# A mixture-of-experts stage: the residual added by TensorE inside the experts' down blocks, and one expert's weights loaded ahead

## The chip, the core and the metric

One core of a Trainium2 chip runs the whole program in one launch. The engines named here are TensorE (PE: matmuls, and PEld for its weight loads), VectorE (DVE), ScalarE (ACT), GpSimd (POOL) and SyncE (SP), which each run their own list of instructions and wait on semaphores; transfers between HBM and the on-chip memory are asked for by SyncE, ScalarE and GpSimd and run on 16 DMA engines. The metric is device time in microseconds; less is better.

## The reference, cut to what matters

A decoder trunk of two layers on 512 rows of 1024 numbers. Each layer is a mixer (not touched by the change) and then a mixture of experts with a residual:

```
ALPHA = (2 * DEPTH) ** 0.25
for layer in range(DEPTH):
    mix = even_mixer(...) if layer % 2 == 0 else odd_mixer(...)
    h = layer_norm(ALPHA * h + mix, ln_g[layer, 0], ln_b[layer, 0])
    ffn = moe_ffn(h, router_w, router_bias, w_gate[layer], w_up[layer], w_down[layer])
    h = layer_norm(ALPHA * h + ffn, ln_g[layer, 1], ln_b[layer, 1])

def expert_block(args):
    xb, e = args
    return (jax.nn.silu(xb @ w_gate[e]) * (xb @ w_up[e])) @ w_down[e]
```

There are 32 experts of width 256. Each row goes to two of them, and its two gate values are divided by their sum, so they add up to one. All arithmetic is float32.

## The kernel before, in words

**Blocks.** The 1024 (row, expert) places are sorted by expert into blocks of 64 rows. Two blocks with different experts form a pair and share the 128 partitions. Pairs 0 to 9 take experts 0 and 1, 2 and 3, ... 18 and 19 by number; further pairs come from a table in a loop of six per turn (`TRIP`), one turn here, so 16 pairs per layer.

**One pair on TensorE**, in this order: `gate_up` (L1893: 16 float32 matmuls, 512 columns each, into bank 2), `turn` for the next pair (L1882: the gathered rows `xg` are transposed into banks 0 and 1), `hidden_t` (L1902: two transposes of the product `hh` into bank 4), `down` (L1916: 8 matmuls, into banks 5 and 6). Beside it ScalarE makes `sg` (silu of the gate half, L839), then copies its half of the next turned rows with gain and bias into `xgt` (L831), then copies the turned hidden rows into `htt` (L844), which `down` waits for, and at last its half of the result into `yt` (L849). VectorE makes `hh` (L1372), its half of `xgt` (L1364) and of `yt` (L1377). GpSimd gathers the rows of a later pair from `h_rows` and scatters `yt` to `y_rows`. `h_rows` holds the normalised rows without gain and bias; these come in with `xgt`.

**Weights.** One pair needs six transfers of 1 MB. There are three buffers (`wgu` and `wd`, slots 0 to 2), so pairs 0 to 2 are loaded ahead. The gate and up weights of pair q + 3 are asked for by SyncE when `gate_up` of pair q is done (`gu_done`), and the down weights by ScalarE (or, in the loop, SyncE) when `down` of pair q is done. Expert 7's down weights have a place of their own, `wdx`, loaded ahead (L434).

**Residual and tail.** During pairs 1 to 4 VectorE multiplies h by ALPHA times gain and adds ALPHA times bias (L1389, L1390, with the vectors in `lnab`). After the last scatter the tail reads both results of each row (`y2`), and per tile of 128 rows adds them with their gates: the left half on VectorE (`add_left`, L1411, two steps), the right half on TensorE (L1958 with diagonals of the gates, and L1960, `ident` with h, for the residual). Statistics and the next layer follow.

Of the kernel before, what the change touches and what calls it, by code (L numbers as in the profile page):

```python
# [62 lines left out]
def trunk(nc, x, w_in_even, i_bias, f_bias, conv_w, conv_b, mlstm_norm_g, ret_norm_g, w_out_even,  # L63
# [6 lines left out]
    P = 128  # L70
# [8 lines left out]
    B = 64  # L79
# [17 lines left out]
    with ctx:  # L97
# [18 lines left out]
        lnab = Zone(4 * KB, 8 * KB).take("lnab", [P, 2, D], f32)  # L116
# [10 lines left out]
        dist = const.take("dist", [P, T], f32)  # L127
        mask = const.take("mask", [P, P], f32)
# [26 lines left out]
        wdx = Zone(const.at, 8 * KB).take("wdx", [P, 2, D], f32)  # L155
# [8 lines left out]
        h = Zone(BASE + 18 * KB, 16 * KB).take("h", [P, NT, D], f32)  # L164
        z = Zone(BASE + 18 * KB, 16 * KB)
# [66 lines left out]
        xgt = z.take("xgt", [P, KT, P], f32)  # L232
# [108 lines left out]
        wdx_in = [sem(f"extra_down_in{l}") for l in range(2)]  # L341
# [15 lines left out]
        h_scaled = sem("h_scaled")  # L357
# [50 lines left out]
        def _(sp):  # L408
# [13 lines left out]
            def load_ln(n):  # L422
                if n == 1 or n == 3:
                    sp.wait_ge(h_scaled, n // 2 + 1)
                    sp.wait_ge(dn_done[n // 2], 4)
                if n == 2:
                    sp.wait_ge(ln_in, 2 * 32)
                for i, w in enumerate((ln_g, ln_b)):
                    sp.dma_start((lngb if n % 2 else lnab)[:, i, :], w[n // 2, n % 2:n % 2 + 1, :].to_broadcast([P, D]))\
                      .then_inc(ln_in, 16)  # L430

            def load_extra_down(l):
                sp.wait_ge(xg_in[l][2], 16)
                sp.dma_start(wdx[:, :, :].rearrange("p k n -> p (k n)"),  # L434
                             w_down[l][7:8].rearrange("a (p k) n -> p (a k n)", p=P)).then_inc(wdx_in[l], 16)
# [32 lines left out]
            def expert_weights(l):  # L468
                for q in range(3, NFIX):
                    sp.wait_ge(gu_done[l], q - 2)  # L470
                    load_gate_up(l, q % 3, (2 * q, 2 * q + 1))
                sp.wait_ge(blk_ready, l + 1)
                iters = sp.value_load(ni[0:1, 0:1], min_val=1, max_val=3)
                with sp.Fori(0, iters) as it:
                    for j in range(TRIP):
                        e = [sp.value_load(be[0:1, ds(2 * TRIP * it + (2 * j + b), 1)], min_val=0, max_val=E - 1)
                             for b in range(2)]
                        load_pair(l, (NFIX + j) % 3, e, TRIP * it + (NFIX + j))
                if l == 0:
# [3 lines left out]
                load_ln(2 * l + 1)  # L483
# [10 lines left out]
            load_ln(0)  # L494
# [20 lines left out]
            load_extra_down(0)  # L515
# [3 lines left out]
            for m in range(2, 18):  # L519
                sp.wait_ge(w_lo, U_ODD + m + 1)  # L520
                odd_unit(m)
                if m == 8:
                    load_ln(2)
# [10 lines left out]
            load_extra_down(1)  # L534
# [138 lines left out]
        def _(act):  # L673
# [150 lines left out]
            def experts(l):  # L824

                def keep_rows(q):
                    act.wait_ge(xg_tr[l], q + 1)
                    if not isinstance(q, int) or q:
                        act.wait_ge(gu_done[l], q)
                    for k in range(4):  # L830
                        ins = act.activation(xgt[:, k, :], bank[0][:, k * P:(k + 1) * P], ACT.Identity,  # L831
                                             scale=lnt[:, l, 0, k:k + 1], bias=lnt[:, l, 1, k:k + 1])
                    ins.then_inc(xgt_a[l], 1)

                def pair(q, par, first):
                    act.wait_ge(gu_done[l], q + 1)
                    if not first:
                        act.wait_ge(hh_ready[l], q)
                    act.activation(sg[:, :], bank[2][:, 0:F], ACT.Silu).then_inc(sg_ready[l], 1)  # L839
                    keep_rows(q + 1)  # L840
                    act.wait_ge(ht_tr[l], q + 1)
                    if not first:
                        act.wait_ge(dn_done[l], q)
                    act.activation(htt[:, :, :], bank[4][:, 0:2 * P].rearrange("p (k t) -> p k t", t=P),  # L844
                                   ACT.Copy).then_inc(ht_sb[l], 1)
                    act.wait_ge(dn_done[l], q + 1)
# [5 lines left out]
                keep_rows(0)  # L852
                for q in range(NFIX):
                    pair(q, q % 2, q == 0)
                    if q + 3 < NFIX:
                        s = q % 3
                        for b in range(2 if q else 1):
# [114 lines left out]
        def _(dve):  # L972
# [275 lines left out]
            def layer_norm():  # L1248
# [4 lines left out]
                dve.wait_ge(ln_in, 32 * 4)  # L1253
# [103 lines left out]
            def experts(l):  # L1357

                def keep_rows(q):
                    dve.wait_ge(xg_tr[l], q + 1)  # L1360
                    if not isinstance(q, int) or q:
                        dve.wait_ge(gu_done[l], q)
                    for k in range(4, 8):
                        ins = dve.tensor_scalar(xgt[:, k, :], bank[1][:, (k - 4) * P:(k - 3) * P], lnt[:, l, 0, k:k + 1],  # L1364
# [3 lines left out]
                def pair(q, first):  # L1368
# [4 lines left out]
                    keep_rows(q + 1)  # L1373
# [5 lines left out]
                keep_rows(0)  # L1379
                for q in range(NFIX):  # L1380
                    pair(q, q == 0)
# [3 lines left out]
                    if 1 <= q <= NT:  # L1385
                        t = q - 1
                        dve.wait_ge(rows_out, 16 * NT * (l + 1))
                        dve.wait_ge(ln_in, 32 * (2 * l + 1))
                        link(dve.scalar_tensor_tensor(h[:, t, :], h[:, t, :], ALPHA, lnab[:, 0, :], ALU.mult, ALU.mult))  # L1389
                        ins = dve.scalar_tensor_tensor(h[:, t, :], lnab[:, 1, :], ALPHA, h[:, t, :], ALU.mult, ALU.add)  # L1390
                        if q == NT:
                            ins.then_inc(h_scaled, 1)
                iters = dve.value_load(ni[0:1, 0:1], min_val=1, max_val=3)
                with dve.Fori(0, iters) as it:
                    for j in range(TRIP):
                        par = (NFIX + j) % 2
                        pair(TRIP * it + (NFIX + j), False)
# [39 lines left out]
            def turn_and_split():  # L1437
                dve.wait_ge(h_scaled, 1)
# [10 lines left out]
            def gain_and_bias():  # L1449
                dve.wait_ge(xt_tr, KT)  # L1450
                dve.wait_ge(ln_in, 2 * 32)
# [7 lines left out]
            route(0)  # L1459
            experts(0)  # L1460
# [143 lines left out]
            dve.wait_ge(h_scaled, 2)  # L1604
# [7 lines left out]
        def _(pe):  # L1612
# [257 lines left out]
            def experts(l):  # L1870
# [15 lines left out]
                def gate_up(q, s, first):  # L1886
# [4 lines left out]
                    for k in range(KT):  # L1891
                        for b in range(2):
                            ins = pe.matmul(bank[2][B * b:B * (b + 1), :], xgt[:, k, B * b:B * (b + 1)],  # L1893
                                            wgu[s][:, b, :, k, :], start=(k == 0), stop=(k == KT - 1))
# [10 lines left out]
                def down(q, s, first, extra=False):  # L1905
                    pe.wait_ge(ht_sb[l], q + 1)
                    if first:
                        pe.wait_ge(tb_ready, l + 1)
                    else:
                        pe.wait_ge(ya_ready[l], q)  # L1910
                        pe.wait_ge(yd_ready[l], q)
                    for n in range(2):
# [10 lines left out]
                for q in range(NFIX):  # L1923
                    s, n = q % 3, (q + 1) % 3
                    pe.wait_ge(wgu_in[l][s], 64 * (q // 3 + 1))
                    gate_up(q, s, q == 0)
# [3 lines left out]
                    pe.wait_ge(wd_in[l][s], 32 * (q // 3 + 1) - (16 if q >= 3 and s == 0 else 0))  # L1930
                    if q == 3:
                        pe.wait_ge(wdx_in[l], 16)
                    down(q, s, q == 0, q == 3)
                pe.wait_ge(blk_ready, l + 1)
                iters = pe.value_load(ni[0:1, 0:1], min_val=1, max_val=3)
                with pe.Fori(0, iters) as it:
                    for j in range(TRIP):
                        q, q0 = TRIP * it + (NFIX + j), NFIX + j
                        s, n = q0 % 3, (q0 + 1) % 3
                        pe.wait_ge(wgu_in[l][s], (TRIP // 3 * 64) * it + 64 * (q0 // 3 + 1))  # L1940
                        gate_up(q, s, False)
# [3 lines left out]
                        pe.wait_ge(wd_in[l][s], (TRIP // 3 * 32) * it + 32 * (q0 // 3 + 1) - (0 if s else 16))  # L1945
                        down(q, s, False)
# [3 lines left out]
            def right_halves(l):  # L1950
# [3 lines left out]
                pe.wait_ge(h_scaled, l + 1)  # L1954
                for t in range(NT):
                    pe.wait_ge(y2_in[t], 16 * (l + 1))
                    for c in range(2):
                        pe.matmul(bank[4 + t][:, :], dga[:, t, c, :], y2[t][:, c * D + C:(c + 1) * D],  # L1958
                                  start=(c == 0), stop=False)
                    pe.matmul(bank[4 + t][:, :], ident[:, :], h[:, t, C:D], start=False, stop=True).then_inc(right_ready, 1)  # L1960
# [218 lines left out]
```

## Time and profile before

| what | us |
|---|---|
| median of three runs (1183.59 to 1186.3) | 1185.07 |
| the profiled execution, whole | 1183.87 |
| its span | 1182.1 |
| TensorE busy in the span | 1026.6 |
| VectorE busy | 496.6 |
| ScalarE busy | 292.1 |

Durations and positions are read from the profiled execution; its span starts at 0, and what lies around the span is 1.8 us. A busy share is an average over stages: in the expert stages (about 320 to 556 us and 907 to 1143 us) the transfers run at their highest rate, elsewhere they do not.

### The profile page before, as it was taken

To read this page: it belongs to the slowest core of one execution; us is meant where nothing else is said; L and a number is where in the kernel's file an instruction comes from. 1 tells how busy PE (TensorE), PEld (TensorE's weight loads), DVE (VectorE), ACT (ScalarE), POOL (GpSimd) and SP (SyncE) were. 2 spreads that over 40 slices of the span, in tenths; PEclk is the share of its full clock that TensorE was granted. 3 is DMA by queue.
4 is the path that set the end of the run, shared out by engine and by line. 5 is a ranking of instruction groups with operands and counts; after the bars stand their busy time and mean duration, and the time that the engine had idled before them with its cause. 6 is when DMAs were issued, how large, how long until landed. Compare 5 with 4: busy or idle time off the path is not lost.

```text
span 1182.1 us, 14606 instructions
## 1 busy us (share of the span) xinstructions
PE 1026.6 (87%) x5590; PEld 678.1 (57%) x5590; DVE 496.6 (42%) x1269; ACT 292.1 (25%) x508; POOL 107.7 (9%) x161
## 2 busy tenths in 40 slices
PE   7999999998388878876899999999984888788863
PEld 6878888887233323332498987888871343243321
DVE  3862575556623211113756444426566232121118
ACT  3343223223111111213222332323331122122110
POOL 5000000000202111111000000000002111111110
PEclk8989999999699999999999999999996999999987
DMA  8345333287679999996522422221495899999944
GB/s 210 101 72 107 72 72 107 72 317 292 254 319 420 424 425 423 426 424 259 214 72 72 143 72 72 73 72 37 190 372 217 349 424 423 424 424 425 424 170 175
DMA packets 73158, 284.85 MB, mean 241 GB/s; under 512 B 10940, under 2 KB 27340, under 8 KB 47488
## 3 DMA queue, kind: packets, MB, share of 16 engines
q1 hardware_dynamic: 57520, 234.90, 52.6%
q10 hardware_dynamic: 4896, 31.46, 6.4%
q0 software_dynamic: 10672, 17.55, 4.2%
q8 instruction: 45, 0.74, 0.2%
q14 instruction: 25, 0.20, 0.0%
HBM read 280.72 MB, written 23.07 MB: 257 GB/s over the span
## 4 chain that ended last, share of the span: by engine, by line
PE 65%; DMA 14%; DVE 7%; SPq 7%; issue 4%; ACT 3%; ACTq 0%; POOLq 0%; DVEq 0%; POOL 0%
PE bank L1691 15%; PE bank L2018 14%; PE bank L1893 12%; DMA wgu<-in_w_up 11%; PE bank L1916 5%; SPq L440 4%; SPq L445 2%; PE bank L2053 2%; PE bank L1709 2%; PE bank L1882 2%; PE bank L2086 2%; PE bank L1795 2%; PE bank L1780 1%; PE bank L1718 1%; PE bank L1985 1%
## 5 line engine op out<-in xcount | busy, mean ns | idle before, releaser
L1893 PE MATMUL bank<-wgu,xgt 128*64 128x512 f32 x1024 | 235.7, 613 | 22.8 <-DMA wgu<-in_w_up 19.3
L1893 PEld LDWEIGHTS bank<-wgu,xgt 128*64 128x64 f32 x1024 | 86.6, 142 | 167.2 <-issue 155.2
L1916 PE MATMUL bank<-wd,htt 128*64 128x512 f32 x496 | 116.8, 597 | 50.0 <-issue 48.4
L984 DVE TENSOR_TENSOR wl<-raw,wh 128x2048 fp32r<-128x2048 f32 x37 | 84.8, 2291 | 133.6 <-ACT wh L684 133.5
L684 ACT ACTIVATE wh<-raw 128x2048 fp32r<-128x2048 f32 x37 | 70.8, 1913 | 154.9 <-PE bank L1691 99.7
L1372 DVE TENSOR_TENSOR hh<-sg,bank 128x256 f32<-128x256 f32 x32 | 13.5, 421 | 225.3 <-ACT sg L839 225.3
L1916 PEld LDWEIGHTS bank<-wd,htt 128*64 128x64 f32 x496 | 39.8, 136 | 104.5 <-issue 104.5
L1377 DVE COPY yt<-bank 128x512 f32<-128x512 f32 x32 | 22.1, 691 | 135.2 <-PE bank L1916 135.2
L831 ACT ACTIVATE xgt<-bank,lnt 128x128 f32<-128x128 f32 x136 | 51.1, 456 | 67.5 <-PE bank L1882 67.5
L839 ACT ACTIVATE sg<-bank 128x256 f32<-128x256 f32 x32 | 12.3, 384 | 215.7 <-PE bank L1893 215.7
L2018 PE MATMUL bank<-xt_hi,wh 128*128 128x512 f32 x160 | 63.4, 397 | 0.6 <-DVE qg L1504 0.6
L2018 PE MATMUL bank<-xt_lo,wh 128*128 128x512 f32 x160 | 62.3, 390 | 0.0
L2018 PE MATMUL bank<-xt_hi,wl 128*128 128x512 f32 x160 | 62.3, 389 | 0.0
L1691 PE MATMUL bank<-xt_hi,wh 128*128 128x512 f32 x128 | 53.2, 415 | 2.8 <-DVE xt_lo L979 2.8
L1882 PEld LDWEIGHTS bank<-ident,xg 128*128 128x128 f32 x272 | 34.1, 195 | 37.4 <-issue 26.0
L849 ACT ACTIVATE yt<-bank 128x512 f32<-128x512 f32 x32 | 19.1, 597 | 137.1 <-PE bank L1916 109.8
L1364 DVE TENSOR_SCALAR xgt<-bank,lnt 128x128 f32<-128x128 f32 x136 | 46.4, 403 | 13.5 <-PE bank L1882 13.4
L1691 PE MATMUL bank<-xt_hi,wl 128*128 128x512 f32 x128 | 52.0, 406 | 0.0
L1691 PE MATMUL bank<-xt_lo,wh 128*128 128x512 f32 x128 | 51.8, 405 | 0.0
L1882 PE MATMUL bank<-ident,xg 128*128 128x128 f32 x272 | 41.0, 296 | 11.1 <-DMA xg<-h_rows,tok 11.1
L1691 PE MATMUL bank<-wh,xt_hi 128*128 128x512 f32 x128 | 50.5, 395 | 0.0
L1691 PE MATMUL bank<-wh,xt_lo 128*128 128x512 f32 x128 | 49.9, 390 | 0.0
(352 smaller groups left out, 1715.1 us busy)
## 6 DMA issues: line engine op xcount, KB each, us to landing
wgu<-in_w_gate SPq DMA_DIRECT2D x64, 1024.0 KB, 20.2
wgu<-in_w_up SPq DMA_DIRECT2D x64, 1024.0 KB, 22.8
wd<-in_w_down SPq DMA_DIRECT2D x36, 1024.0 KB, 24.6
wd<-in_w_down ACTq DMA_DIRECT2D x26, 1024.0 KB, 10.3
raw<-in_w_in_even SPq DMA_DIRECT2D x15, 1024.0 KB, 7.9
raw<-in_w_in_odd SPq DMA_DIRECT2D x28, 512.0 KB, 4.4
y<-y_rows SPq DMA_DIRECT2D x8, 1024.0 KB, 8.4
h<-in_x SPq DMA_DIRECT2D x8, 512.0 KB, 4.9
```

The costliest lines, as they stand in the source:

```text
L440: sp.dma_start(wgu[s][:, b, i, :, :].rearrange("p k f -> p (k f)"), w[l][ds(e, 1)].rearrange("a (p k) f -> p (a k f)", p=P)).then_inc(wgu_ ...
L445: sp.dma_start(wd[s][:, b, :, :].rearrange("p k n -> p (k n)"), w_down[l][ds(e, 1)].rearrange("a (p k) n -> p (a k n)", p=P)).then_inc(wd_ ...
L684: act.activation(wh[slot][:, :, :], raw_of(u, slot)[:, :, :], ACT.Copy).then_inc(w_hi, 1)
L831: ins = act.activation(xgt[:, k, :], bank[0][:, k * P:(k + 1) * P], ACT.Identity, scale=lnt[:, l, 0, k:k + 1], bias=lnt[:, l, 1, k:k + 1])
L984: dve.tensor_tensor(wl[slot][:, :, :], raw_of(u, slot)[:, :, :], wh[slot][:, :, :], ALU.subtract)\
L1364: ins = dve.tensor_scalar(xgt[:, k, :], bank[1][:, (k - 4) * P:(k - 3) * P], lnt[:, l, 0, k:k + 1], lnt[:, l, 1, k:k + 1], ALU.mult, ALU.add)
L1691: ins = pe.matmul(bank[i][:, :], a, b, start=(k == 0 and n == 0), stop=(k == 7 and n == 2))
L1709: ins = pe.matmul(bank[4 * c + i][:, :], yp[:, kk, i * P:(i + 1) * P], wp[c][:, kk, :], start=(kk == 0 and n == 0), stop=False)
L1882: ins = pe.transpose(bank[k // 4][:, (k % 4) * P:(k % 4 + 1) * P], xg[s][:, k:D:KT], ident[:, :])
L1893: ins = pe.matmul(bank[2][B * b:B * (b + 1), :], xgt[:, k, B * b:B * (b + 1)], wgu[s][:, b, :, k, :], start=(k == 0), stop=(k == KT - 1))
L1916: ins = pe.matmul(bank[5 + n][B * b:B * (b + 1), :], htt[:, k, B * b:B * (b + 1)], w[:, n * 512:(n + 1) * 512], start=(k == 0), stop=(k == 1))
L2018: ins = pe.matmul(bank[i][:, :], a, b, start=(k == 0 and n == 0), stop=(k == 7 and n == 2))
```

## The change

Each expert's result now has ALPHA times its input row added before it leaves TensorE. `residual` multiplies the turned rows `xgt`, which hold gain and bias, by `aident` (ALPHA on the diagonal) into banks 5 and 6, ahead of `down`, which then adds to them. As a row's two gates add up to one, the two results weighted by them hold ALPHA times h once. `xgt` has two buffers, since the residual reads it after the next rows are turned. ScalarE copies `htt` ahead of the next `xgt`. The scalings of h, the loads of `lnab` and the matmul with h in the tail are gone; `add_left` starts with a plain multiply.

The places of h (16 KB per partition, as `wgx`) and of `lnab` (as `wdx0`) take the weights of expert 6, the first of the fourth pair, ahead: its down weights behind those of the first three pairs, its gate and up weights when h is stored and turned. Pair 3 then asks for expert 7's gate and up alone.

```
-        lnab = Zone(4 * KB, 8 * KB).take("lnab", [P, 2, D], f32)
+        spare = Zone(4 * KB, 12 * KB)
+        wdx = [spare.take("wdx0", [P, 2, D], f32)]
+        xgt = [spare.take("xgt1", [P, KT, P], f32)]
...
+        wgx = Zone(BASE + 18 * KB, 16 * KB).take("wgx", [P, 2, KT, F], f32)
...
-            def load_extra_down(l):
+            def load_extra(l):
+
+                def down(e):
+                    sp.dma_start(wdx[e - 6][:, :, :].rearrange("p k n -> p (k n)"),
+                                 w_down[l][e:e + 1].rearrange("a (p k) n -> p (a k n)", p=P)).then_inc(wdx_in[l], 16)
+
+                down(6)
+                sp.wait_ge(rows_out, 16 * NT * (l + 1))
+                sp.wait_ge(rt_ps, NT * (l + 1))
+                for i, w in enumerate((w_gate, w_up)):
+                    sp.dma_start(wgx[:, i, :, :].rearrange("p k f -> p (k f)"),
+                                 w[l][6:7].rearrange("a (p k) f -> p (a k f)", p=P)).then_inc(wgx_in[l], 16)
                 sp.wait_ge(xg_in[l][2], 16)
...
+                down(7)
...
                 for q in range(3, NFIX):
                     sp.wait_ge(gu_done[l], q - 2)
-                    load_gate_up(l, q % 3, (2 * q, 2 * q + 1))
+                    if q == 3:
+                        load_gate_up(l, 0, (7,), at=1)
+                    else:
+                        load_gate_up(l, q % 3, (2 * q, 2 * q + 1))
...
                     act.activation(sg[:, :], bank[2][:, 0:F], ACT.Silu).then_inc(sg_ready[l], 1)
-                    keep_rows(q + 1)
                     act.wait_ge(ht_tr[l], q + 1)
...
                                    ACT.Copy).then_inc(ht_sb[l], 1)
+                    keep_rows(q + 1, 1 - par)
                     act.wait_ge(dn_done[l], q + 1)
...
-                    if 1 <= q <= NT:
-                        t = q - 1
-                        dve.wait_ge(rows_out, 16 * NT * (l + 1))
-                        dve.wait_ge(ln_in, 32 * (2 * l + 1))
-                        link(dve.scalar_tensor_tensor(h[:, t, :], h[:, t, :], ALPHA, lnab[:, 0, :], ALU.mult, ALU.mult))
-                        ins = dve.scalar_tensor_tensor(h[:, t, :], lnab[:, 1, :], ALPHA, h[:, t, :], ALU.mult, ALU.add)
...
-                for c in range(2):
-                    link(dve.scalar_tensor_tensor(hs, y2[t][:, c * D:c * D + C], ga[:, c, t:t + 1], hs, ALU.mult, ALU.add))
+                link(dve.tensor_scalar(hs, y2[t][:, 0:C], ga[:, 0, t:t + 1], None, ALU.mult))
+                link(dve.scalar_tensor_tensor(hs, y2[t][:, D:D + C], ga[:, 1, t:t + 1], hs, ALU.mult, ALU.add))
...
+                def residual(q, par, first):
+                    if first:
+                        pe.wait_ge(tb_ready, l + 1)
+                        pe.wait_ge(aident_ready, 1)
+                    else:
+                        pe.wait_ge(ya_ready[l], q)
+                        pe.wait_ge(yd_ready[l], q)
+                    for k in range(KT):
+                        for n in range(2):
+                            pe.matmul(bank[5 + n][:, k:512:KT], xgt[par][:, k, :], aident[:, 64 * n:64 * (n + 1)],
+                                      start=(k == 0), stop=False)
...
-                                w = wdx[:, k, :] if extra and b else wd[s][:, b, k, :]
+                                w = wdx[b][:, k, :] if extra else wd[s][:, b, k, :]
                                 ins = pe.matmul(bank[5 + n][B * b:B * (b + 1), :], htt[:, k, B * b:B * (b + 1)],
-                                                w[:, n * 512:(n + 1) * 512],
-                                                start=(k == 0), stop=(k == 1))
+                                                w[:, n * 512:(n + 1) * 512], start=False, stop=(k == 1))
...
-                    pe.matmul(bank[4 + t][:, :], ident[:, :], h[:, t, C:D], start=False, stop=True).then_inc(right_ready, 1)
```

TensorE, first two pairs of layer 0, in its order before (a float32 matmul stands once here and twice in the trace):

```order
L1882 MATMUL bank<-ident,xg_156 128x128 x8
L1893 MATMUL bank<-wgu_145,xgt 64x512 x16
L1882 MATMUL bank<-ident,xg_157 128x128 x8
L1902 MATMUL bank<-ident,hh 128x128 x2
L1916 MATMUL bank<-wd_146,htt 64x512 x8
L1893 MATMUL bank<-wgu_147,xgt 64x512 x16
```

The same place in the changed kernel (`xgt_162` and `xgt_50` are the two buffers of `xgt`):

```order
L1878 MATMUL bank<-ident,xg_159 128x128 x8
L1890 MATMUL bank<-wgu_148,xgt_162 64x512 x16
L1878 MATMUL bank<-ident,xg_160 128x128 x8
L1899 MATMUL bank<-ident,hh 128x128 x2
L1911 MATMUL bank<-aident,xgt_162 128x64 x16
L1920 MATMUL bank<-wd_149,htt 64x512 x8
L1890 MATMUL bank<-wgu_150,xgt_50 64x512 x16
```

The 16 matmuls of L1911 stand new between the hidden rows' transposes and down.

ScalarE in the first pair and at the start of the second, before:

```order
L839 ACTIVATE sg<-bank 128x256
L831 ACTIVATE xgt<-bank,lnt 128x128 x4
L844 ACTIVATE htt<-bank 128x256
L858 DMA wd_146<-in_w_down 128x2048
L849 ACTIVATE yt_160<-bank 128x512
```

And in the changed kernel:

```order
L846 ACTIVATE sg<-bank 128x256
L850 ACTIVATE htt<-bank 128x256
L838 ACTIVATE xgt_50<-bank,lnt 128x128 x4
L856 ACTIVATE yt_163<-bank 128x512
L846 ACTIVATE sg<-bank 128x256
```

`htt` stands ahead of the four copies into `xgt`, and the first pair no longer issues a down load.

SyncE's queue from the last load of the first three pairs to the fifth pair (`wgu_149` is slot 2, `wgu_145` slot 0, `wgu_147` slot 1), before:

```order
L440 DMA wgu_149<-in_w_up 128x2048
L434 DMA wdx<-in_w_down 128x2048
L440 DMA wgu_145<-in_w_gate 128x2048
L440 DMA wgu_145<-in_w_up 128x2048
L440 DMA wgu_145<-in_w_gate 128x2048
L440 DMA wgu_145<-in_w_up 128x2048
L440 DMA wgu_147<-in_w_gate 128x2048
```

And in the changed kernel (`wdx_49` is expert 6's place, `wdx_88` expert 7's; slots 2, 0 and 1 are `wgu_152`, `wgu_148` and `wgu_150`):

```order
L449 DMA wgu_152<-in_w_up 128x2048
L434 DMA wdx_49<-in_w_down 128x2048
L441 DMA wgx<-in_w_gate 128x2048
L441 DMA wgx<-in_w_up 128x2048
L434 DMA wdx_88<-in_w_down 128x2048
L449 DMA wgu_148<-in_w_gate 128x2048
L449 DMA wgu_148<-in_w_up 128x2048
L449 DMA wgu_150<-in_w_gate 128x2048
```

Three loads moved ahead of the stage, and slot 0 gets two loads in place of four when the first pair's `gate_up` is done; the fifth pair's loads stand behind the same wait as before.

## Rows read from the trace of the kernel before

**Rows 1.** The page: busy times; TensorE's clock and GB/s in 40 slices.

```profile
PE 1026.6 (87%) x5590; PEld 678.1 (57%) x5590; DVE 496.6 (42%) x1269; ACT 292.1 (25%) x508; POOL 107.7 (9%) x161
...
PEclk8989999999699999999999999999996999999987
...
GB/s 210 101 72 107 72 72 107 72 317 292 254 319 420 424 425 423 426 424 259 214 72 72 143 72 72 73 72 37 190 372 217 349 424 423 424 424 425 424 170 175
```

**Rows 2.** The page, costliest groups: busy us, mean ns | idle ahead, its releaser.

```profile
L1893 PE MATMUL bank<-wgu,xgt 128*64 128x512 f32 x1024 | 235.7, 613 | 22.8 <-DMA wgu<-in_w_up 19.3
...
L1916 PE MATMUL bank<-wd,htt 128*64 128x512 f32 x496 | 116.8, 597 | 50.0 <-issue 48.4
```

**Rows 3.** Chain that ended last, layer 0's expert stage: start us, us, what.

```profile
335.24 3.65 PE bank L1916 x16
...
348.76 3.65 PE bank L1916 x16
...
362.29 3.65 PE bank L1916 x16
...
513.56 28.28 DMA wgu<-in_w_up
...
552.15 3.67 PE bank L1916 x16
```

**Rows 4.** The same chain, first and last down block of layer 1.

```profile
922.39 3.65 PE bank L1916 x16
...
1139.74 3.67 PE bank L1916 x16
```

**Rows 5.** Timeline of the second pair: start us, us, engine, line, operation.

```profile
346.69 0.50 PE L1902 MATMUL bank<-ident,hh 128*128 128x128 f32 x2
...
346.89 1.50 ACT L831 ACTIVATE xgt<-bank,lnt 128x128 f32<-128x128 f32 x4 [0.71 <-PE bank L1882]
...
348.27 0.39 ACT L844 ACTIVATE htt<-bank 128x256 f32<-128x256 f32 x1
```

**Rows 6.** Groups by form, TensorE's weight loads; the third shape is the load.

```profile
L1916 PEld LDWEIGHTS bank<-wd,htt 128*64 128x64 f32 x496 | 39.8, 136 | 104.5 <-issue 104.5
...
L1795 PEld LDWEIGHTS bank<-v,pt 128*128 128x128 f32 x160 | 18.9, 192 | 0.4
...
L1666 PEld LDWEIGHTS bank<-lnt,rw 128*32 128x32 f32 x16 | 0.6, 112 | 0.1
L1639 PEld LDWEIGHTS bank<-ident,cwr 5*128 5x128 f32 x8 | 0.6, 136 | 0.4 <-issue 0.4
```

**Rows 7.** Timeline of L1666's loads, and L1795 in the chain.

```profile
73.73 0.58 PEld L1666 LDWEIGHTS bank<-lnt,rw 128*32 128x32 f32 x16
...
125.77 2.23 PE bank L1795 x20
```

**Rows 8.** DMA queues from 332 to 345.7 us: packets, MB, share.

```profile
q1 hardware_dynamic: 562, 4.18, 76.3%
q10 hardware_dynamic: 80, 0.66, 12.4%
```

**Rows 9.** Busy time by stretch; the last three: clock, DMA share, GB/s.

```profile
310.00:315.00 5.00, 0.59 (x8) 0.44 (x8) 4.01 (x13) 0.00 (x0) 0.00 (x0) 0.50 0.04 15
```

**Rows 10.** Timeline of both tails: VectorE's steps, TensorE's right half.

```profile
565.81 1.54 DVE L1411 SCALAR_TENSOR_TENSOR h<-y,ga,h 128x512 f32<-128x512 f32 x2 [3.04 <-DMA y<-y_rows]
...
567.63 1.02 PE L1960 MATMUL bank<-h,ident 128*128 128x512 f32 x2
...
568.69 0.70 DVE L1414 BATCH_NORM_STATS2 stat<-bank 128x6 f32<-128x512 f32 x1 [0.61 <-PE bank L1960]
...
574.87 1.00 DVE L1426 TENSOR_SCALAR h<-h,rstd,nmr 128x512 f32<-128x512 f32 x2
...
1159.37 1.98 PE L1958 MATMUL bank<-y,dga 128*128 128x512 f32 x4 [0.73 <-DMA y<-y_rows]
```

More of the change, by code:

```diff
@@ L127, in trunk @@
         dist = const.take("dist", [P, T], f32)
+        aident = Zone(const.at, KB).take("aident", [P, P], f32)
         mask = const.take("mask", [P, P], f32)
@@ L231, in trunk @@
         xg = [z.take(f"xg{i}", [P, D], f32) for i in range(3)]
-        xgt = z.take("xgt", [P, KT, P], f32)
+        xgt.insert(0, z.take("xgt0", [P, KT, P], f32))
         z = Zone(A + 16 * KB, 8 * KB)
@@ L340, in trunk @@
         wd_in = [[sem(f"down_in{l}{i}") for i in range(3)] for l in range(2)]
-        wdx_in = [sem(f"extra_down_in{l}") for l in range(2)]
+        wdx_in, wgx_in = ([sem(f"extra_{s}_in{l}") for l in range(2)] for s in ("down", "gate_up"))
+        aident_ready = sem("alpha_ident_ready")
         y_out = [[sem(f"rows_scattered{l}{i}") for i in range(2)] for l in range(2)]
@@ L533, in _ @@
             load_pair(1, 1, (2, 3))
-            load_extra_down(1)
+            load_extra(1)
             expert_weights(1)
@@ L851, in experts @@
                 act.wait_ge(blk_ready, l + 1)
-                keep_rows(0)
+                keep_rows(0, 0)
                 for q in range(NFIX):
                     pair(q, q % 2, q == 0)
-                    if q + 3 < NFIX:
+                    if 0 < q < NFIX - 3:
                         s = q % 3
-                        for b in range(2 if q else 1):
+                        for b in range(2):
                             act.dma_start(wd[s][:, b, :, :].rearrange("p k n -> p (k n)"),
@@ L1357, in experts, with keep_rows, pair @@
             def experts(l):
-                def keep_rows(q):
+                def keep_rows(q, par):
                     dve.wait_ge(xg_tr[l], q + 1)
-                    if not isinstance(q, int) or q:
-                        dve.wait_ge(gu_done[l], q)
                     for k in range(4, 8):
-                        ins = dve.tensor_scalar(xgt[:, k, :], bank[1][:, (k - 4) * P:(k - 3) * P], lnt[:, l, 0, k:k + 1],
+                        ins = dve.tensor_scalar(xgt[par][:, k, :], bank[1][:, (k - 4) * P:(k - 3) * P], lnt[:, l, 0, k:k + 1],
                                                 lnt[:, l, 1, k:k + 1], ALU.mult, ALU.add)
                     ins.then_inc(xgt_d[l], 1)
-                def pair(q, first):
+                def pair(q, par, first):
                     dve.wait_ge(sg_ready[l], q + 1)
@@ L1459, in _ @@
             route(0)
+            dve.tensor_scalar(aident[:, :], ident[:, :], ALPHA, None, ALU.mult).then_inc(aident_ready, 1)
             experts(0)
@@ L1884, in turn, with gate_up @@
                     ins.then_inc(xg_tr[l], 1)
-                def gate_up(q, s, first):
+                def gate_up(q, s, par, first, extra=False):
                     pe.wait_ge(xgt_a[l], q + 1)
@@ L1892, in gate_up @@
                         for b in range(2):
-                            ins = pe.matmul(bank[2][B * b:B * (b + 1), :], xgt[:, k, B * b:B * (b + 1)],
-                                            wgu[s][:, b, :, k, :], start=(k == 0), stop=(k == KT - 1))
+                            w = wgx[:, :, k, :] if extra and not b else wgu[s][:, b, :, k, :]
+                            ins = pe.matmul(bank[2][B * b:B * (b + 1), :], xgt[par][:, k, B * b:B * (b + 1)],
+                                            w, start=(k == 0), stop=(k == KT - 1))
                     ins.then_inc(gu_done[l], 1)
@@ L1929, in experts @@
                     hidden_t(q, q == 0)
-                    pe.wait_ge(wd_in[l][s], 32 * (q // 3 + 1) - (16 if q >= 3 and s == 0 else 0))
+                    residual(q, q % 2, q == 0)
                     if q == 3:
-                        pe.wait_ge(wdx_in[l], 16)
-                    down(q, s, q == 0, q == 3)
+                        pe.wait_ge(wdx_in[l], 32)
+                    else:
+                        pe.wait_ge(wd_in[l][s], 32 * (q // 3 + (0 if q > 3 and s == 0 else 1)))
+                    down(q, s, q == 3)
                 pe.wait_ge(blk_ready, l + 1)
@@ L1944, in experts @@
                         hidden_t(q, False)
-                        pe.wait_ge(wd_in[l][s], (TRIP // 3 * 32) * it + 32 * (q0 // 3 + 1) - (0 if s else 16))
-                        down(q, s, False)
+                        residual(q, q0 % 2, False)
+                        pe.wait_ge(wd_in[l][s], (TRIP // 3 * 32) * it + 32 * (q0 // 3 + (1 if s else 0)))
+                        down(q, s)
             router(0)
@@ L1957, in right_halves @@
                     for c in range(2):
-                        pe.matmul(bank[4 + t][:, :], dga[:, t, c, :], y2[t][:, c * D + C:(c + 1) * D],
-                                  start=(c == 0), stop=False)
-                    pe.matmul(bank[4 + t][:, :], ident[:, :], h[:, t, C:D], start=False, stop=True).then_inc(right_ready, 1)
+                        ins = pe.matmul(bank[4 + t][:, :], dga[:, t, c, :], y2[t][:, c * D + C:(c + 1) * D],
+                                  start=(c == 0), stop=(c == 1))
+                    ins.then_inc(right_ready, 1)
             def turn_half(half):
```

60 lines of the change are left out of this document (22 added, 38 removed).

## The prediction

> **What bounds the kernel now.** I read the slices of the page first [rows 1]. TensorE is busy 87% of the span at a clock near full, so it is the engine to watch; but the row of GB/s shows two stretches in which the transfers stand flat at 423 to 426 GB/s. Those are the two expert stages, and there the share of PE alone decides nothing. The costliest groups [rows 2] name two kinds of idle time in them: gate and up (L1893) waited 22.8 us, 19.3 of it for weights, and down (L1916) lost 50.0 us in 31 starts, about 1.6 us each, put down to "issue". The chain in order of time [rows 3] shows the shape of layer 0: early down blocks begin 13.53 us apart (348.76 to 362.29), and the last pair's weights land at 513.56 + 28.28 = 541.84, ten us before the last down block begins (552.15).
>
> From the first down block to the last are 15 periods: 552.15 - 335.24 = 216.91 us in layer 0, 1139.74 - 922.39 = 217.35 in layer 1 [rows 3, 4]. Fifteen periods of 13.53 would be 202.95. So 13.96 and 14.40 us are time that TensorE lost to weights that came late (the waits, and the slower matmuls after them). This is the slack of the stage: TensorE can be made slower by that much, 0.9 us in each of 16 pairs, before the layer gets longer.
>
> Inside one pair [rows 5] the reader should follow ScalarE. The hidden rows are turned at 346.69. ScalarE is then copying the next rows (346.89, 1.50 us) and gets to `htt` only at 348.27; down starts at 348.76 [rows 3]. That is the wait put down to "issue": the order on ScalarE.
>
> **The residual on TensorE.** After the turning of the hidden rows TensorE gets 16 float32 matmuls per pair, each with its own load of 128 columns and 64 columns to stream. Each matmul of the code is two in the trace (L1893 stands 16 times for a pair in the program's order and 32 times in the trace's chain), so 32 loads and 32 streams. No row shows this form, so I bound it.
> The load: loads of 32, 64 and 128 columns last 112, 136 and 192 ns [rows 6], some 0.83 ns more for each column, so 128 columns should take about 107 ns of the loading path, and the rest is latency that overlaps. That a load can set the pace is seen at L1666: 16 loads of 32 columns with almost nothing to stream take 0.58 us, (0.58 - 0.11) / 15 = 31 ns each, where 32 x 0.83 = 27 [rows 7]. Scaled: 128 columns, 107 + 4 = 111 ns.
> The stream: L1795 streams 128 or 129 columns behind loads of 128; 20 of them take 2.23 us of the chain, 111 ns each [rows 6, 7]. Half the columns would stream in 55 ns. That same row shows loads and streams overlapping: 107 and 107 would be 214 in turn.
> So one step costs at least 55 ns (the stream alone) and at most 107 + 55 = 162 (no overlap); I take 111, the load's pace, because L1795 already runs at it and L1666 shows it with nothing to stream. The block is 32 x 0.111 = 3.55 us.
>
> The Trainium skill speaks on both sides here, in "TensorE: Matmul & The Clock Gate". Its section "Back-to-back issue gap" puts an isolated matmul at N / 2.4 + 2.5 ns; with two passes over 64 columns that is an estimate of 56 ns and a block of 1.8 us, which would change nothing. Its section "LDWEIGHTS (loading the stationary operand)" gives columns / 1.2, 107 ns for 128, and so 3.4 us. The row of L1666, paced by its loads, bears out the second.
>
> Where it lies: the two transposes begin at 346.69 and give way at 346.69 + 2 x 0.111 = 346.91; the residual runs to 350.46; down begins at about 350.51 in place of 348.76. The moved copy of `htt` is hidden: ScalarE now takes it as soon as the hidden rows are turned (346.69 + 0.50, copy 0.39 us), ready near 347.7, under the residual. So the wait goes, and 1.75 us per pair are still added: a period of 15.28 us. The copy of the next rows, now behind `htt`, ends near 349.2, far ahead of the next gate and up; if it were not, its 1.50 us would show there.
>
> Is the stage then still held by weights? The last weights landed at 541.84. They start later by the first pair's 1.75 us, and by what the next two parts add, some 545 in all. TensorE would reach that pair near 554.6 (down at 337.3 + 15 x 15.28 = 566.5, gate and up 11.9 us ahead of it). No weights are waited for. Layer 0: 15 x 15.28 = 229.2, less 216.91, plus the first pair's own 1.75: **+14.0 us**. Layer 1: 229.2 - 217.35 + 1.75 = **+13.6 us**.
>
> **The weights ahead.** Expert 6's three transfers (3.15 MB, 7.4 us at 424 GB/s) leave the stage and go into the gap ahead of it, where 15 GB/s flow at 310 to 315 us [rows 9]. Is that worth 7.4 us? The fifth pair's weights are asked for when the second pair's gate and up is done, before and after; its buffer is free no earlier. In the window from the first request to that moment (332 to 345.7) the trace has moved 4.18 MB on SyncE's queue of the 4.19 asked, and 0.66 of 1.05 on ScalarE's [rows 8]: 0.4 MB are left, 1 us. With 3.15 MB less the queues simply run dry some 7 us earlier and wait. The gain is at most 1 us, an empty queue's start costs about that much, and with TensorE as the bound neither counts: 0.
>
> **Start of the stage.** The 2 MB for `wgx` wait for all of h to be stored and turned, so they run close to the gather of the first rows, which the first pair waits for. Between nothing (the queue is idle there) and 1 us (half the bandwidth while 0.4 MB pass); I take **+0.3 us** a layer. `aident` is one small instruction under the gather.
>
> **The tail.** TensorE loses the matmul of `ident` with h, 1.02 us per tile (L1960), for which VectorE waited 0.61 us [rows 10]. VectorE's first of two steps becomes a plain multiply: 0.77 us (1.54 for two, L1411) to 0.50 (1.00 for two, L1426), 0.27 for each of four tiles. Layer 0: 0.61 + 3 x 0.27 = **-1.4 us** (bounds 0 and 1.7). Layer 1: the third tile's rows arrive at 1159.37 [rows 10] whatever happens, so what is saved before them is lost; half of the wait and two to three steps remain, **-1.0 us**.
>
> **At nothing.** VectorE's eight scalings of h per layer lay under gate and up, where VectorE waits for TensorE. The two loads of the first gain and bias fell in stages without a full queue. ScalarE's single weight issue in the first pair lay under the same matmuls. The second `xgt` removes a wait that was always met. Should VectorE ever be late, each scaling would be worth 1.2 us; nothing waits on it.
>
> **The sum.** 14.0 + 13.6 + 0.6 - 2.4 = +25.8 us. The profiled execution took 1183.87 us (span 1182.1 and 1.8 around it), so 1209.7; the median of the runs, 1185.07, lies 1.2 above it, so **1210.9**. Steps of 104 to 115 ns, 0 to 1 us at each start and tails of -3 to -1 make this case's own range 1206 to 1216.
>
> **The rivals.**
> *The streams set the pace* (0.15): a step of 55 to 65 ns, a block of 1.8 to 2.1 us, down at most 0.3 us later than now. The layers stay bound by transfers; they end about 1.5 us later each (the start, the first pair, the queue that starts empty) and the tails give 2.4 back: 1184 to 1187, no change. For it: contiguous loads of transposes (L1639, 5 rows of 128 columns) last only 136 ns [rows 6]. Against it: float32 loads for true matmuls last 192, and that is the form here. It decides below 84 ns a step: there 16 pairs cost less than the slack of 14 us.
> *The weights ahead shorten the stage* (0.05), on the other side: if the queue had real backlog when the fifth pair is asked for, 7.4 us per layer and the tails would give 1185.1 - 14.8 - 2.4 = 1167.9. It needs the step under about 70 ns as well, since the slack shrinks to 6.6 us. The 0.4 MB of [rows 8] speak against it.
> *In between* (0.07): 84 to 104 ns, 1186 to 1206.
> *No overlap of load and stream* (0.03): 162 ns, a block of 5.2 us, 3.4 more per pair: 32 x 3.4 - 28.4 + 0.6 - 2.4 = +79, 1264. L1795 speaks against it.
>
> **Chances.** The forecast has 0.70. A change of under 0.2% (2.4 us), about what a measurement of this kernel can tell from none, comes from the first rival mostly (0.10 of its 0.15, 0.02 faster, 0.03 slower) and a little of the third. Faster: 0.05 + 0.02 = 0.07. Slower: 0.70 + 0.06 + 0.03 + 0.03 = 0.82. Same: 0.11. The range must take in nearly all of the forecast's and part of the first rival's: 1184 to 1219.
>
> **What would show it.** In the changed profile: 32 loads of the residual about 111 ns apart, 3.55 us a block; no "issue" ahead of down; down blocks 15.3 us apart in both layers and no wait for `wgu` after the first pairs; GB/s below 424 in the stage, and a hole of some 7 us in the second pair, after the first load; VectorE not waiting for the right half. I am wrong if the block takes under 2.7 us, or if the transfers are still flat at 424 to the end of the stage.

## The result

The changed kernel takes **1213.58 us** (median of 4 runs, 1212.25 to 1217.13) against 1184.33 for the kernel before beside it: a ratio of 1.0247, 95% interval 1.0222 to 1.0272. It is slower by 29 us; the forecast was 1210.9. The profiled execution took 1213.6 us with a span of 1211.6.

The page of the changed kernel, the rows that answer to [rows 1]:

```profile
PE 1122.6 (93%) x6598; PEld 769.9 (64%) x6598; DVE 475.7 (39%) x1254; ACT 292.2 (24%) x508; POOL 104.8 (9%) x161
...
PEclk9989999999699999999899999999996999999996
...
GB/s 213 92 70 103 70 70 87 111 352 293 269 270 421 423 425 423 425 404 116 217 70 72 103 70 70 70 72 34 264 389 253 286 421 426 423 425 424 384 26 203
```

TensorE is busy 96 us longer. The transfers still run at 421 to 426 GB/s in the stages, but look at the two slices that end each stage: 404 and 116, 384 and 26. The transfers are done, and TensorE is not. The costliest groups say the same, against [rows 2]:

```profile
L1890 PE MATMUL bank<-wgu,xgt 128*64 128x512 f32 x992 | 229.9, 603 | 3.4 <-ACT xgt L838 3.4
...
L1911 PE MATMUL bank<-aident,xgt 128*128 128x64 f32 x1024 | 117.9, 273 | 0.0
L1911 PEld LDWEIGHTS bank<-aident,xgt 128*128 128x128 f32 x1024 | 117.2, 192 | 0.0
L1920 PE MATMUL bank<-wd,htt 128*64 128x512 f32 x480 | 109.6, 599 | 0.0
```

Gate and up waited 22.8 us and now wait 3.4, put down to the copy of the rows and not to weights, and of the 50.0 us ahead of down nothing is left. In their place stands L1911, the residual, with 117.9 us. The chain in order of time (start, us, what) answers to [rows 3, 4], with layer 0's first two down blocks and the last, and then layer 1's first and last:

```profile
334.58 3.52 PE bank L1911 x32
338.10 3.58 PE bank L1920 x16
...
350.00 3.52 PE bank L1911 x32
353.52 3.58 PE bank L1920 x16
...
569.55 3.61 PE bank L1920 x16
...
939.44 3.58 PE bank L1920 x16
...
1170.85 3.61 PE bank L1920 x16
```

A down block begins every 15.42 us (338.10 to 353.52), and no weights stand in the chain of either stage. The span can be cut at these starts and at the two first gathers (315.08 and 918.17 now); every piece is after less before, [rows 3, 4] and the same chain there:

| stretch | layer 0 | layer 1 |
|---|---|---|
| up to the first gather | -0.5 | (tail of layer 0) |
| gather to first down block | +3.4 | +2.7 |
| first to last down block, 15 periods | 231.45 - 216.91 = +14.5 | 231.41 - 217.35 = +14.1 |
| last down block to the next gather, or the end | -3.0 | -1.6 |

The sum is +29.5, the difference of the spans.

### The profile page after: what moved, and what is told of

It reads as the page before. It is cut to its first block, busy times and chain, and to the rows that moved or that the text cites. A ratio compares the mean times of both kernels' runs of the same rounds, so it can differ in the third digit from the quotient of the medians.

```text
span 1211.6 us, 16529 instructions
## 1 busy us (share of the span) xinstructions
PE 1122.6 (93%) x6598; PEld 769.9 (64%) x6598; DVE 475.7 (39%) x1254; ACT 292.2 (24%) x508; POOL 104.8 (9%) x161
## 4 chain that ended last, share of the span: by engine, by line
PE 86%; DVE 8%; ACT 3%; DMA 2%; issue 1%; ACTq 0%; SPq 0%; POOLq 0%; DVEq 0%; POOL 0%
PE bank L1890 19%; PE bank L1687 15%; PE bank L2025 14%; PE bank L1920 9%; PE bank L1911 9%; PE bank L1878 3%; PE bank L2060 2%; PE bank L1705 2%; PE bank L2093 2%; PE bank L1791 1%; PE bank L1776 1%; PE bank L1714 1%; PE bank L1899 1%; PE bank L1992 1%; ACT h L813 1%
## 5 line engine op out<-in xcount | busy, mean ns | idle before, releaser
L1890 PE MATMUL bank<-wgu,xgt 128*64 128x512 f32 x992 | 229.9, 603 | 3.4 <-ACT xgt L838 3.4
L1890 PEld LDWEIGHTS bank<-wgu,xgt 128*64 128x64 f32 x992 | 74.8, 139 | 143.1 <-issue 143.1
L1911 PE MATMUL bank<-aident,xgt 128*128 128x64 f32 x1024 | 117.9, 273 | 0.0
L1911 PEld LDWEIGHTS bank<-aident,xgt 128*128 128x128 f32 x1024 | 117.2, 192 | 0.0
L1920 PE MATMUL bank<-wd,htt 128*64 128x512 f32 x480 | 109.6, 599 | 0.0
L1920 PEld LDWEIGHTS bank<-wd,htt 128*64 128x64 f32 x480 | 31.8, 136 | 53.4 <-issue 51.4
```

Source lines behind the costliest of these rows:

```text
L1890: ins = pe.matmul(bank[2][B * b:B * (b + 1), :], xgt[par][:, k, B * b:B * (b + 1)], w, start=(k == 0), stop=(k == KT - 1))
L1911: pe.matmul(bank[5 + n][:, k:512:KT], xgt[par][:, k, :], aident[:, 64 * n:64 * (n + 1)], start=(k == 0), stop=False)
```

## The experiments

Each is told beside the changed kernel (1213.6) and the kernel before, which stood at 1183.5 to 1184.9 in the three sets. Theory A is the forecast's: the loads of the residual make TensorE the bound, and the weights ahead are worth nothing. Step means the time from one of the 32 residual instructions of a pair to the next.

**no_residual.** The residual's matmuls are taken out.

```
-                            pe.matmul(bank[5 + n][:, k:512:KT], xgt[par][:, k, :], aident[:, 64 * n:64 * (n + 1)],
-                                      start=(k == 0), stop=False)
...
-   w[:, n * 512:(n + 1) * 512], start=False, stop=(k == 1))
+   w[:, n * 512:(n + 1) * 512], start=(k == 0), stop=(k == 1))
```

> Leaves the residual out of the result (the 32 TensorE instructions per pair are gone, down starts its banks itself); all else is the changed kernel. Theory A (the loads of the residual make TensorE the bound, and the weights ahead are worth nothing): down follows the hidden rows' transposes after about 1.0 us, TensorE's own period falls to 12.4 to 12.6 us, the transfers set the pace again, 15 periods take 214 to 218 us per layer, and only the cheaper tails are left: 1178 to 1183 us. Rival C (the weights ahead shorten a stage that transfers bind by 7.4 us per layer): 15 periods in about 210 us, 1164 to 1168. Rival D (the cost lies in another part of the change): 1195 or more.

1175.69 us, 0.9915 of before (0.9884 to 0.9947). Its chain, second and third pair:

```profile
345.29 0.39 ACT htt L850
345.68 0.14 issue
345.82 3.65 PE bank L1916 x16
...
358.34 3.65 PE bank L1916 x16
```

TensorE's own period is 12.52 us, and yet 15 periods take 216.1 us (layer 0) and 215.2 (layer 1): transfers bind again. So the whole of the 29 us goes with the residual; rival D is out. Rival C wanted 210 us for 15 periods: out. The time is 2 us below my range; this execution's first gather began 2.2 us earlier than before's, in a part of the program that the change does not touch (over all kernels of this study it began between 311.6 and 315.6).

**half_load and half_stream.** What sets the residual's pace? The first loads 64 columns in place of 128, the second streams 32 in place of 64.

```
+ pe.matmul(bank[5 + n][0:B, k:512:KT], xgt[par][:, k, 0:B], aident[:, 64 * n:64 * (n + 1)],
```

> Leaves the residual out for the second expert's 64 rows: loads of 64 columns in place of 128, streams of 64 as before, 32 instructions as before. Theory A (loads set the pace by their columns): a step of 53 to 58 ns, a block of 1.7 to 1.9 us, periods bound by transfers, 1178 to 1184 us. Rival B' (streams, or writing every eighth column of the bank, set the pace): a step stays at 110 ns, a block of 3.5 us, 1213.

```
+ pe.matmul(bank[3 + 4 * n][:, k:256:KT], xgt[par][:, k, :], aident[:, 64 * n:64 * n + 32],
```

> Leaves the residual out of the result: the 32 instructions per pair write into two unused banks, every eighth column as before, with loads of 128 columns as before and streams of 32 columns in place of 64. Theory A: a step stays at 107 to 111 ns, a block of 3.5 us, 1213 us. Rival B': 55 ns a step, a block of 1.8 us, 1178 to 1184.

The chain of half_load, second pair:

```profile
348.23 1.95 PE bank L1911 x31
350.18 3.49 PE bank L1920 x16
```

The chain of half_stream, first and second pair:

```profile
334.42 3.49 PE bank L1911 x32
337.91 3.58 PE bank L1920 x16
...
349.81 3.79 PE bank L1911 x32
353.60 4.92 PE bank L1920 x16
```

Half the load gives 1.95 / 31 = 63 ns a step (31 of the 32 are in the trace), a little above the 53 to 58 that I expected; half the stream leaves the first block at 3.49 / 32 = 109 ns, where the full one has 3.52 / 32 = 110. The load sets the pace, by its columns; streaming and writing every eighth column do not. Rival B' is out.

Both times missed what I expected. half_stream took 1263.09 us in its one run, 50 more than the changed kernel: behind the residual the down block takes 4.92 us in place of 3.58, and that is the clock, which also stretches the later residual blocks, such as the 3.79 us here (last section). half_load took 1187.89 in one run; I ran it again:

> The kernel of half_load once more, with more runs: the residual is left out for the second expert's 64 rows. If the 6 us by which layer 1's stage was longer there (15 periods in 222.6 us against 215.9 in layer 0) belong to that one execution, the median is 1178 to 1184 and both layers take 215 to 217 us; if they belong to the kernel, 1186 to 1190 and 222 us again.

1185.89 us, 1.0018 of before (1.0006 to 1.0031), between the two expectations; its layer 0 takes 215.6 us for 15 periods and its layer 1 222.6 again. So it belongs to the kernel. Why layer 1 takes 7 us more stays open. It works on rows that layer 0 left without half of the residual, but all its transfers together have the changed kernel's bytes.

**half_rows and rows_grouped.** Each half of the residual has a diagonal in 64 of the 128 rows only, so it can contract over these alone. half_rows alternates lower and upper rows; rows_grouped has all of the lower first (the two loops change places).

```
- pe.matmul(bank[5 + n][:, k:512:KT], xgt[par][:, k, :], aident[:, 64 * n:64 * (n + 1)],
+ pe.matmul(bank[5 + n][:, k:512:KT], xgt[par][64 * n:64 * (n + 1), k, :],
+           aident[64 * n:64 * (n + 1), 64 * n:64 * (n + 1)],
```

> Computes the same: each residual matmul contracts over the 64 partitions whose diagonal is not zero, so it loads 128 columns of 64 rows in place of 128 of 128. Theory A as I put it (a load's pace goes by its columns): a step stays at 110 ns, a block at 3.5 us, 1213. Rival (pace by rows times columns, or the two halves of the rows run beside each other): 55 ns or less, a block of 1.8 us or less, transfers bind, 1178 to 1184.

> Computes the same: the residual contracts over 64 partitions, but all matmuls of the lower 64 rows come first and then all of the upper 64, where the run with halved rows alternated. If a load's pace goes by rows times columns: 60 ns a step as with the alternating order, 1178 to 1184. If the gain came from two halves of the array working beside each other: about 110 ns a step, a block of 3.5 us, 1207 to 1214.

half_rows: **1181.06 us**, 0.9965 of before (0.9948 to 0.9982), better than both kernels; its step is not the 110 ns of theory A but the rival's. rows_grouped, one run: 1248.4, above both of its expectations, again by the clock (last section). Their chains, the second pair's residual and down, half_rows first:

```profile
344.58 1.93 PE bank L1911 x32
346.51 3.58 PE bank L1921 x16
```

```profile
347.91 3.35 PE bank L1911 x32
351.26 5.20 PE bank L1921 x16
```

60 ns a step alternating, 3.35 / 32 = 105 in groups (104 in the pairs after). The loads are the same; their order differs, and with it the order of the two banks that they write. No run takes these apart, but other rows speak against the banks: the changed kernel alternates them too, at 110 ns, and the 31 ns of L1666 [rows 7] are all written to one bank. So fewer rows don't make a load shorter; what pays is to go from one half of the rows to the other at each step, so that one half's load and the other half's work run beside each other.

The Trainium skill says in "TensorE: Matmul & The Clock Gate", section "LDWEIGHTS (loading the stationary operand)", that the contracted rows don't count; the 105 ns agree. The Trainium skill says on the same page, section "The mechanism", that a load goes beside running matmuls only where its row group (the set of rows that it uses) is another; the 60 ns against 105 agree, but "only" is too strong here, as the changed kernel's loads of all 128 rows run beside streams too (110 ns, and 109 with half the stream).

**no_ahead and rows_no_ahead.** Expert 6's transfers go back into the stage, once with the full loads of the residual (changed kernel) and once with half_rows.

```
-                    if q == 3:
-                        load_gate_up(l, 0, (7,), at=1)
-                    else:
-                        load_gate_up(l, q % 3, (2 * q, 2 * q + 1))
+                    load_gate_up(l, q % 3, (2 * q, 2 * q + 1))
```

> Computes the same as the changed kernel, with the residual's full loads; expert 6's three transfers are asked for inside the stage again, as in the kernel before. Theory A (TensorE is the bound, and nothing waits for weights): periods stay at 15.42 us, no weights waited for beyond the first pairs, 1211 to 1216, the changed kernel's own time. Rival C (the weights ahead take 7.4 us a layer off): 1220 or more.

> Computes the same: the residual contracts over 64 partitions (60 ns a step), and expert 6's three transfers are asked for inside the stage again. Theory A (without the load ahead the transfers only start without their hole in the second pair): 15 periods in 216 to 218 us, 1180 to 1185, at most 1.5 us a layer over the kernel that loads ahead. Rival C: 7 us a layer more, 1190 to 1196.

1212.68 us, 1.0252 of before (1.0223 to 1.0281): the changed kernel's time without its loads ahead. With half_rows 1182.07, 0.9982 (0.9965 to 0.9999), 1 us over half_rows, and the intervals overlap. Both came as theory A expected. The weights ahead are worth nothing that shows, whether TensorE or the transfers bind.

**ahead_used and ahead_used_full.** If that is because the next request waits for a buffer, asking earlier must pay. Expert 6's two places free half of buffer 0 for gate and up and all of it for down; so expert 8's gate and up, and the fifth pair's down, are asked for one period earlier, and the buffers are used in turn by halves up to pair 9.

```
-                        load_gate_up(l, 0, (7,), at=1)
...
+                    if q > 6:
+                        load_gate_up(l, (q - 1) % 3, (2 * q,), at=1)
+                    load_gate_up(l, q % 3, (2 * q + 1, 2 * q + 2) if q < 6 else (2 * q + 1,))
...
-                    if 0 < q < NFIX - 3:
-                        s = q % 3
+                    if q < NFIX - 3 and q != 3:
+                        s, n = (q, q + 4) if q < 3 else ((q + 2) % 3, q + 3)
```

> Computes the same: the residual contracts over 64 partitions, expert 6 is loaded ahead, and the room that this frees is used at once: the fifth pair's first expert (gate and up) and its down weights are asked for when the first pair's gate and up, and its down, are done, one period earlier. Theory A (the weights ahead bring nothing because the next request waits for a buffer and the queue runs dry for 7 us): the hole in the second pair closes, 15 periods fall from 216 to 208 to 211 us, and with two layers the time falls to 1165 to 1171. Rival (the stage is long for another reason): 1178 to 1184.

> Computes the same as the changed kernel, with its full loads of the residual, and asks for the fifth pair's weights a period earlier. Theory A (TensorE is the bound at 15.42 us a period, no weights are waited for): nothing changes, 1210 to 1216. Rival (the early request is worth its 7 us a layer whatever sets the pace): 1197 to 1203.

With half_rows: **1169.11 us**, 0.988 of before (0.9863 to 0.9898), the best of the study. With the full loads: 1213.55, 1.0254 (1.0233 to 1.0276), no gain. Both came as theory A expected. The second pair in the changed kernel and in ahead_used by stretches (length; busy of PE, PEld, DVE, ACT, POOL; granted clock; DMA share; GB/s), with the first and last down block of layer 0 from its chain:

```profile
334.00:350.00 16.00, 16.00 (x97) 8.77 (x96) 2.82 (x8) 2.76 (x7) 2.03 (x2) 1.00 0.52 177
350.00:365.00 15.00, 15.00 (x89) 7.80 (x88) 2.16 (x6) 2.76 (x7) 2.01 (x2) 1.00 0.98 396
```

```profile
334.00:350.00 16.00, 16.00 (x102) 7.22 (x100) 2.48 (x6) 2.76 (x7) 2.03 (x2) 1.00 1.01 415
```

```profile
333.38 3.58 PE bank L1927 x16
...
542.50 3.61 PE bank L1927 x16
```

177 GB/s is the hole that the changed kernel leaves: half of the stretch without transfers, some 8 us. ahead_used fills it (415), and 15 periods take 209.12 us in layer 0 and 209.86 in layer 1 in place of 216, close to TensorE's own 15 x 13.83 = 207.4.

## Why the prediction was right

The forecast's mechanism held: 1213.58 measured, 1210.9 forecast, inside its own range of 1206 to 1216. That it came so close is in part luck, as terms missed in both directions. By its steps:

- **The step of 111 ns.** Measured 110 (3.52 / 32), and half_load and half_stream show the cause that was argued. One bound was read wrongly: I took L1795's 111 ns for streaming and so 55 for half as many columns, but its loads have 128 columns too. Down streams 512 columns in 3.65 / 16 = 228 ns [rows 3], so 64 would take 28 by that estimate. The prediction's estimate of 56 ns has the same slip: the two passes of a float32 matmul are already two of the 32 steps. So the lower bound, and the first rival's 55 to 65 ns, stood too high; the value I chose did not hang on it.
- **The overlap.** Load and stream overlap. The fourth rival's 162 ns should have been 107 + 28 = 135, a block of 4.3 us; the block took 3.52, and half_stream, with half as much to stream, saved 1 ns a step.
- **The order on ScalarE.** The timeline of the second pair, which answers to [rows 5]:

```profile
349.49 0.50 PE L1899 MATMUL bank<-ident,hh 128*128 128x128 f32 x2
...
349.71 3.66 PEld L1911 LDWEIGHTS bank<-aident,xgt 128*128 128x128 f32 x32
...
350.03 0.38 ACT L850 ACTIVATE htt<-bank 128x256 f32<-128x256 f32 x1 [1.05 <-PE bank L1899]
350.31 1.50 ACT L838 ACTIVATE xgt<-bank,lnt 128x128 f32<-128x128 f32 x4
...
353.45 3.65 PE L1920 MATMUL bank<-wd,htt 128*64 128x512 f32 x16
```

`htt` is ready 3 us before down needs it, and the copy of the next rows ends at 351.8: both hidden, as forecast. From the transposes to down are 3.96 us, where I had 3.82 (350.51 - 346.69): I let the residual begin 0.22 us after the transposes, and in the chain they give way after 0.34 to 0.36. That is 0.14 for each pair, and with one slower period at the loop's start the period is 15.43 on average and not 15.28. This term was too small by 2.2 us a layer, 4.5 of the 29.
- **No weights waited for.** Right: none in the chain after the first pair, and no_ahead and ahead_used_full do not move the time.
- **The weights ahead, 0.** Right, and for the reason given: without the residual's pace they save 1 us at most, and what they lacked was a request, as ahead_used shows. The hole was forecast at 7 us.
- **The start, +0.3.** The gathers took 0.21 and 0.09 us longer, inside the bounds. But the first gate and up took 9.70 us for 8.51, and 9.11 for 8.45. Their granted clock tells why, the changed kernel's stretches, and then one of the kernel before:

```profile
326.00:328.00 2.00, 2.00 (x8) 0.78 (x6) 0.00 (x0) 0.00 (x0) 0.00 (x0) 0.50 0.14 49
328.00:330.00 2.00, 2.00 (x10) 0.58 (x9) 0.00 (x0) 0.00 (x0) 0.00 (x0) 0.81 0.00 0
330.00:332.00 2.00, 2.00 (x12) 0.73 (x10) 0.00 (x0) 0.00 (x0) 0.00 (x0) 1.00 0.00 0
```

```profile
326.00:328.00 2.00, 2.00 (x10) 0.72 (x8) 0.00 (x0) 0.00 (x0) 0.00 (x0) 0.84 0.50 197
```

It stood at 1.2 GHz (0.50) up to 328 and beyond; in the kernel before it rose ahead of 328. This is a term that I did not have, 1.9 us for both layers.
- **The tails, -1.4 and -1.0.** Measured -3.0 and -1.6. In layer 0 VectorE's steps were sized about right; the changed kernel's timeline, against [rows 10], and last the third tile of layer 1:

```profile
583.14 0.49 DVE L1407 TENSOR_SCALAR h<-y,ga 128x512 f32<-128x512 f32 x1 [3.04 <-DMA y<-y_rows]
583.25 1.95 PE L1965 MATMUL bank<-y,dga 128*128 128x512 f32 x4 [0.63 <-DMA y<-y_rows]
583.66 0.75 DVE L1408 SCALAR_TENSOR_TENSOR h<-y,ga,h 128x512 f32<-128x512 f32 x1
...
585.24 0.70 DVE L1411 BATCH_NORM_STATS2 stat<-bank 128x6 f32<-128x512 f32 x1
...
1189.17 1.98 PE L1965 MATMUL bank<-y,dga 128*128 128x512 f32 x4 [0.48 <-DMA y<-y_rows]
...
1190.13 0.47 DVE L1407 TENSOR_SCALAR h<-y,ga 128x512 f32<-128x512 f32 x1
```

In layer 0 VectorE no longer waits for the right half (0.61 us before), and from its first step (583.14, 565.81 before) to the chain's last ScalarE scaling ahead of the transposes (604.14, 588.38) are 21.00 us for 22.57: -1.6, where I had -1.4. In layer 1 a premise failed: I held the arrival of the third tile's rows fixed, but TensorE has them 18.32 us after the last down block began (1189.17 - 1170.85), where it was 19.63 (1159.37 - 1139.74). VectorE comes to that tile only at 1190.13, 19.28 us after that block began, so by my estimate some 0.3 of the 1.6 hang on the earlier rows; why they came sooner was not tested. The rest of layer 0's 3.0 us is a clock again: the last 16 transposes of that tail took 2.04 us at 1.00 here, in the changed kernel first, and 3.41 at 0.56 in the kernel before:

```profile
605.64:607.68 2.04, 2.04 (x18) 2.04 (x19) 0.23 (x1) 1.29 (x3) 0.76 (x3) 1.00 0.00 0
```

```profile
589.88:593.29 3.41, 3.41 (x18) 3.41 (x19) 1.17 (x3) 2.25 (x5) 0.75 (x3) 0.56 0.00 0
```
- **The signs.** The hole came, some 8 us. One sign failed: GB/s below 424 in the stage. Once past the hole the changed kernel's slices show 421 to 426, as the kernel before has 420 to 426 [rows 1]. So a flat row of GB/s does not tell which side binds; the chain does, with weights in it before and none now.

The span grew by 29.5 us where the sum had 25.8: 4.5 more from the periods, 1.9 from the clock of the first gate and up, 2.2 less from the tails, 0.5 less ahead of the stage. Why the clock rose later or earlier at these two places was not tested.

## What to carry to other kernels

Work that is moved onto an engine off the bound is free only up to the slack of its stage: here 0.9 us a pair, and the residual took 1.9. For small matmuls count the loads first: here 128 columns cost 110 ns whether 32 or 64 were streamed, and half the load or two halves of the rows in turn brought it to 63 and 60. Data loaded ahead saves nothing by itself; look for the request that has to move up when a buffer comes free, and for the hole in the transfers that shows that it did not.

## What the runs showed of the hardware

**Where the residual did less, TensorE became slower.** half_stream and rows_grouped, one execution each, have blocks of 3.3 to 3.8 us of residual like the changed kernel's 3.5, but with half of the columns or half of the rows in it. In both the granted clock begins to fall in that block and is lower still in the down block behind it, by the stretches of half_stream (residual, down, then from gate and up to the next residual), of rows_grouped and of the changed kernel (residual, down):

```profile
349.81:353.60 3.79, 3.79 (x35) 3.73 (x35) 1.05 (x4) 1.78 (x5) 0.00 (x0) 0.90 0.93 376
353.60:358.52 4.92, 4.92 (x19) 1.61 (x20) 0.00 (x0) 0.00 (x0) 0.00 (x0) 0.73 1.01 421
358.52:366.83 8.31, 8.31 (x46) 3.43 (x41) 1.43 (x3) 0.98 (x2) 2.01 (x2) 1.00 0.98 359
```

```profile
347.91:351.26 3.35, 3.35 (x34) 3.25 (x36) 1.06 (x4) 1.78 (x5) 0.00 (x0) 0.97 0.91 374
351.26:356.46 5.20, 5.20 (x18) 1.63 (x20) 0.00 (x0) 0.00 (x0) 0.00 (x0) 0.69 1.02 425
```

```profile
350.00:353.52 3.52, 3.52 (x34) 3.45 (x35) 1.05 (x4) 1.78 (x5) 0.00 (x0) 1.00 0.86 361
353.52:357.10 3.58, 3.58 (x18) 1.27 (x20) 0.00 (x0) 0.00 (x0) 0.00 (x0) 1.00 1.04 433
```

Part of the down block runs at 1.2 GHz, in most pairs, and it takes 1.2 to 1.7 us longer each time: 1263.09 and 1248.4 us against 1213.6. The short blocks of half_rows and half_load, 1.9 us, are followed by down blocks of 3.58 and 3.49 us without that loss. Why the clock falls was not tested. PE is shown busy throughout, so the busy share does not warn of it; the granted clock does.

**The first gate and up of a stage** took 9.0 to 10.1 us in 16 of the 18 stages of the kernels that load expert 6 ahead (8.4 and 8.5 in the other two), and 8.4 to 8.5 in five of the six of the others (9.9 in the sixth), by one execution of each kernel. It mostly goes with the loads ahead; why was not tested.
